# Pooled differences projected in the first stage, slot weights on VectorE, nine-slot quads: one layer of a hybrid pooling and state-space block on eight cores

## What was changed

- The 64 products of the pooled differences with the pooling half of the input projection leave the units of the third stage. They are accumulated in two banks of PSUM in the first stage, one `pool_step` for each block k, from weights in 32 loads of 256 KB. The differences stay in SBUF and the scaling by `gmul` is done there by ScalarE. The two banks are evicted early in the second pass, stored to HBM and loaded back as `pds`.
- The first pass holds two tiles of `u`, and the second pass computes six in full.
- The slot weights `W9_first` are computed by VectorE after `vertical(1)`, where GpSimd did it before it zeroed the second set of pads.
- In each quad, `slots` weights and reduces nine slots instead of ten. The tenth, the core's own states, is copied by ScalarE and no longer by VectorE. The sign changes of `cq` are folded into the operations that build `F`.

```diff
+MF = M1 - 1
...
-        pd_scr = scratch("pd_scr", [128, KT, len(WINDOWS), OWN])
+        pool_scr = scratch("pool_scr", [128, PW])
...
+        inv_bc = [nc.alloc_sbuf_tensor_at(f"inv_bc{i}", [128, 2, OWN], f32, offset=hi_row(KT - 4 + i) + 4096) for i in range(2)]
+        pdif_row = {b: nc.alloc_sbuf_tensor_at(f"pdif_row{b}", [128, 2, 2 * TOK], f32, offset=hi_row(4 * b + 2)) for b in (0, 2)}
...
-        UNITS = [("z", n // 4, n % 4) for n in range(8)] + [("pool", i, h) for i in range(2) for h in range(2)]
-        UNITS += [("z", n // 4, n % 4) for n in range(8, KT)] + [("pool", i, h) for i in range(2, 4) for h in range(2)]
-        UNITS += [("pool_turn", 0, 0), ("pool_mix", 0, 0), ("branch_turn", 0, 0)]
+        UNITS = [("z", n // 4, n % 4) for n in range(KT)] + [("pool_turn", 0, 0), ("pool_mix", 0, 0), ("branch_turn", 0, 0)]
...
-        BANKS1 = [((0, 0), (1, 0), (6, 0)), ((2, 0), (3, 0), (6, 256)), ((4, 0), (5, 0), (7, 0))]
-        W_TILES = 8 + 4 * (NM - M1 + 1)
+        BANKS1 = [((0, 0), (1, 0), (6, 0)), ((2, 0), (3, 0), (6, 256))]
+        W_TILES = 8 + 4 * (NM - MF)
...
+                sp.dma_start(w_raw1[j % 3][:, :, :], a["w_ssm1"][j, :, :, 0:128 * MF]).then_inc(sm(f"w1_loaded{j % 3}"), 16)
+
+            def pool_load(first, last):
+                for p in range(first, last):
+                    if p == 0:
+                        sp.wait_ge(sm("tables_stored"), 16 * 2)
+                    if p >= 3:
+                        sp.wait_ge(sm("w_pl_used"), p - 2)
+                    src = a["w_pool"][2 * (p % 2):2 * (p % 2) + 2, p // 16, :, PGW * (p // 2 % 8):PGW * (p // 2 % 8 + 1)]
+                    sp.dma_start(w_pl[p % 3][:, :].rearrange("p (i c) -> p i c", i=2), src.rearrange("i p c -> p i c")).then_inc(sm(f"w_pl_loaded{p % 3}"), 16)
+
+            pool_at = {22: (0, 3), 35: (3, 4), 37: (4, 6), 39: (6, 8), 43: (8, 11), 51: (11, 12), 53: (12, 14), 55: (14, 16), 59: (16, 19)}
...
+                if u == AT["z", 2, 0]:
+
+                    sp.wait_ge(sm("gate_summed"), 1)
+                    sp.wait_ge(sm("pool_stored"), 16 * 2)
+                    sp.dma_start(pds[:, :], pool_scr).then_inc(sm("pds_loaded"), 16)
...
-                mm = u_step(k, m, (w_hi1[j % 2][:, k % 2, cut], w_lo1[j % 3][:, k % 2, cut]), (0, 1, 2) if m < 2 else (0, 1))
-                if k % 2 == 1 and m == M1 - 1:
+                mm = u_step(k, m, (w_hi1[j % 2][:, k % 2, cut], w_lo1[j % 3][:, k % 2, cut]))
+                if k % 2 == 1 and m == MF - 1:
...
+            def pool_step(k):
+
+                if k % 4 == 0:
+                    pe.wait_ge(sm("dif_scaled"), k // 4 + 1)
+                for half in range(2):
+                    p = 2 * k + half
+                    pe.wait_ge(sm(f"w_pl_loaded{p % 3}"), 16 * (p // 3 + 1))
+                    for i in range(2):
+                        mm = pe.matmul(ps[:, 4 + half, PGW * i:PGW * (i + 1)], pooled(k)[:, 2 * half + i, :], w_pl[p % 3][:, PGW * i:PGW * (i + 1)],
+                                       start=k == 0 and i == 0, stop=k == KT - 1, skip_group_check=True)
+                    mm.then_inc(sm("w_pl_used"), 1)
...
-                    if b > 1 and k % 4 > 0:
-                        if b == 2 and k == 1:
-                            pe.wait_ge(sm("rstd_evicted"), 1)
-                            pe.wait_ge(sm("pT_evicted"), 4)
-                        u_steps1(4 * (b - 2) + k // 4, k % 4 - 1)
+                    if b == 2 and k == 0:
+                        pe.wait_ge(sm("rstd_evicted"), 1)
+                        pe.wait_ge(sm("pT_evicted"), 4)
+                    if b > 1 and k % 2 == 0 and k < 8:
+                        pool_step(4 * (b - 2) + k // 2)
+                    if b > 1 and k % 2 == 1:
+                        u_steps1(4 * (b - 2) + k // 4, k // 2 % 2)
...
-            for k in range(8, 16):
-                for m in range(M1):
-                    u_steps1(k, m)
+            for b in range(2, 4):
+                for n in range(8):
+                    if n < 4:
+                        pool_step(4 * b + n)
+                    u_steps1(4 * b + n // 2, n % 2)
...
-                    mm = u_step(4 * kq + kk, m, (w_hi2[t % 2][:, kk, :], w_lo2[t % 3][:, kk, :]), (0, 1, 2) if m >= M1 else (2,))
+                    mm = u_step(4 * kq + kk, m, (w_hi2[t % 2][:, kk, :], w_lo2[t % 3][:, kk, :]))
...
+                act.wait_ge(sm("mod_ready"), b + 1)
+                act.wait_ge(sm("dif_ready"), b + 1)
+                for k in range(4 * b, 4 * b + 4):
+                    d = pooled(k)
+                    e = act.activation(d, d, ACT.Copy, scale=gmul[:, k, 0:1])
+                e.then_inc(sm("dif_scaled"), 1)
...
+            def pool_evict(i):
+                if i > 0:
+                    act.wait_ge(sm("pool_stored"), 16)
+                act.activation(pool_out[:, :], ps[:, 4 + i, :], ACT.Copy).then_inc(sm("pool_evicted"), 1)
+                act.wait_ge(sm("pool_evicted"), i + 1)
+                act.dma_start(pool_scr[:, PW // 2 * i:PW // 2 * (i + 1)], pool_out[:, :]).then_inc(sm("pool_stored"), 16)
...
+            def own_states(q):
+
+                if q % QB == 0 and q > 0:
+                    act.wait_ge(sm("hs_ready"), q // QB)
+                act.wait_ge(sm("s_read"), q + 1)
+                g0 = GQ * (q % QB)
+                for rows, way in ((slice(0, 64), slice(None)), (slice(64, 128), slice(None, None, -1))):
+                    own = ps[rows, 0:GQ, 2 * NPAST * OC:2 * NC].rearrange("p g (ri c) -> p g ri c", ri=2)
+                    e = act.activation(Sown[rows, g0:g0 + GQ, :, :], own[:, :, :, way], ACT.Copy)
+                e.then_inc(sm("own_copied"), 1)
...
-            def scale_dif(i):
-                act.wait_ge(sm(f"dif_loaded{i % 2}"), 16 * (i // 2 + 1))
-                for k in range(KT):
-                    e = act.activation(dif[i % 2][:, k, :], dif[i % 2][:, k, :], ACT.Copy, scale=gmul[:, k, 0:1])
-                e.then_inc(sm("dif_scaled"), 1)
...
+            def slot_weights():
+
+                dve.tensor_copy(AP[:, 0, :, :], pw[:, 0, :, :])
+                link(dve.tensor_copy(AP[:, 1, :, :], step[:, :, :]))
+                powers(AP, NPAST - 1, atmp)
+                for k in range(NOTH):
+                    for rows, p in ((slice(0, 64), NOTH - 1 - k), (slice(64, 128), k)):
+                        e = TS(W9_first[rows, NCTX + k, :, :], AP[rows, p, :, :], omask[rows, k:k + 1], None, ALU.mult)
+                link(e)
+                for s in range(NCTX):
+                    link(TS(W9_first[:, s, :, :], AP[:, 0, :, :], csel[:, s, 0:1], None, ALU.mult))
+                    for p in range(1, NPAST):
+                        link(STT(W9_first[:, s, :, :], AP[:, p, :, :], csel[:, s, p:p + 1], W9_first[:, s, :, :], ALU.mult, ALU.add))
+                dve.sem_inc(sm("weights_ready"), 1)
...
             vertical(1)
+            slot_weights()
             difference(0)
             for b in range(4):
                 for k in range(4 * b, 4 * b + 4):
                     if k % 2 == 0:
                         w_lo(k // 2, w_raw1, w_hi1, w_lo1)
                     h_low(k)
-                    if b < 2:
-                        normalize(k + 8, k + 9)
+                    if b < 1:
+                        normalize(2 * k + 8, 2 * k + 10)
...
-                TS(cq[:, c, :, 1, :], cq[:, c, :, 1, :], -1.0, None, ALU.mult)
-                link(TS(cq[:, c, :, 2, :], cq[:, c, :, 0, :], -1.0, None, ALU.mult))
...
-                for ri, e0, e1 in ((0, 0, 1), (1, 1, 2)):
-                    TT(t0, cb(e0), qb(0), ALU.mult)
-                    link(TT(t1, cb(e1), qb(1), ALU.mult))
-                    link(TT(F[:, s, :, ri, :].rearrange("p g (j h) -> p g j h", j=JP), t0, t1, ALU.add))
+                f_re, f_im = (F[:, s, :, ri, :].rearrange("p g (j h) -> p g j h", j=JP) for ri in range(2))
+                TT(t0, cb(0), qb(0), ALU.mult)
+                link(TT(t1, cb(1), qb(1), ALU.mult))
+                link(TT(f_re, t0, t1, ALU.subtract))
+                TT(t0, cb(1), qb(0), ALU.mult)
+                link(TT(t1, cb(0), qb(1), ALU.mult))
+                link(STT(f_im, t0, -1.0, t1, ALU.mult, ALU.subtract))
...
-                src = ps[:, 0:GQ, 0:2 * NC].rearrange("p g (s c) -> p g s c", c=OC)
-                t0, t1 = (TV[:, i, :].rearrange("p (g s c) -> p g s c", g=GQ, c=OC) for i in range(2))
-                wr, wi = (WT[:, GQ * q:GQ * (q + 1), i, :].unsqueeze(2).broadcast_to([128, GQ, 2 * NSLOT, OC]) for i in range(2))
+                src = ps[:, 0:GQ, 0:2 * NPAST * OC].rearrange("p g (s c) -> p g s c", c=OC)
+                t0, t1 = (TV[:, i, 0:GQ * 2 * NPAST * OC].rearrange("p (g s c) -> p g s c", g=GQ, c=OC) for i in range(2))
+                wr, wi = (WT[:, GQ * q:GQ * (q + 1), i, :].unsqueeze(2).broadcast_to([128, GQ, 2 * NPAST, OC]) for i in range(2))
...
-                g0 = GQ * (q % QB)
```

(97 more changed lines are left out.)

124 lines of the change are left out of this document (60 added, 64 removed).

## The program it belongs to

```python
h  = rmsnorm(x, norm_g) * (1 + scale) + shift       # adaLN from c: three blocks of 2048
hc = rmsnorm(ctx, norm_g) * (1 + scale_c) + shift_c # 256 context tokens
proj = h @ in_w                                     # 2048 -> 4096
u_pool, u_ssm, z = proj[..., :1024], proj[..., 1024:2048], proj[..., 2048:]
# pooling: 4 channel groups g of 256, 2D box means of size 2/4/8/16 on a grid 64 wide
pool_out[g] = ((box_mean(u_pool[g], w[g]) - u_pool[g]) @ pool_w[g]) * pool_scale
# state space: 64 groups of 16 channels, 64 complex states each, forward and backward,
# started from the states that the context leaves (hs_cf, hs_cb)
hs_f, hs_b = s5_scan(u_ssm, ..., hs_cf), s5_scan(u_ssm, ..., hs_cb, reverse=True)
y = gelu(readout(hs_f) + readout(hs_b) + d_skip * u_ssm)
y1, y2 = split(y @ glu_w + glu_b)
branch = concat([pool_out, y1 * sigmoid(y2)]) * silu(z)
x = rmsnorm(x + gate * (branch @ out_w), final_g)
```

## The kernel as it stood

| | |
|---|---|
| time of three runs, median (lowest to highest) | 881.08 us (879.53 to 902.8) |
| the profiled execution, its own time | 884.69 us |
| its span on the slowest core (all cores) | 882.5 us (861.8 to 882.5) |
| TensorE busy | 662.1 us (75%) |
| VectorE busy | 551.8 us (63%) |
| ScalarE busy | 188.4 us (21%) |
| GpSimd busy | 353.0 us (40%) |
| bytes moved by DMA | 173.23 MB, mean 196 GB/s |

### Its profile

How to read it: one execution, slowest core, us unless ns; L and a number is a source line. 1 busy time by engine, 2 the same in 40 slices (tenths; PEclk the granted TensorE clock), 3 DMA queues, 4 the chain that set the end, 5 groups by cost and what they waited for, 6 DMA issues and landing times.

```text
span 882.5 us, 9957 instructions; the slowest of 8 cores (861.8 to 882.5 us)
## 1 busy us (share of the span) xinstructions
PE 662.1 (75%) x3752; PEld 443.6 (50%) x3752; DVE 551.8 (63%) x695; ACT 188.4 (21%) x365; POOL 353.0 (40%) x420
## 2 busy tenths in 40 slices
PE   2545449595897999999555567956796597998994
PEld 0011016354686778888433336933674496663442
DVE  6979389796434345421276899999869999400004
ACT  3611043525442111111000023111023212001011
POOL 0099568293600000000457848872967475000000
PEclk9975559897988999999778777786768687866998
DMA  8979996882136887735979898699657744934991
GB/s 223 316 209 297 269 284 198 258 244 92 65 84 182 209 196 224 215 95 102 206 161 225 247 213 208 178 220 205 203 133 196 229 93 131 331 76 163 301 322 48
DMA packets 93641, 173.23 MB, mean 196 GB/s; under 512 B 26645, under 2 KB 54293, under 8 KB 92569
## 3 DMA queue, kind: packets, MB, share of 16 engines
q1 hardware_dynamic: 60330, 154.17, 62.9%
q10 hardware_dynamic: 32000, 12.07, 6.5%
q0 software_dynamic: 1264, 6.36, 1.9%
HBM read 155.20 MB, written 13.17 MB: 191 GB/s over the span
## 4 chain that ended last, share of the span: by engine, by line
PE 32%; DVE 28%; DMA 17%; POOL 7%; SPq 4%; issue 4%; ACTq 3%; ACT 3%; DVEq 0%; POOLq 0%
PE ps L632 5%; PE ps L477 5%; PE ps L478 5%; PE ps L479 5%; DMA gate_w<-in_ada_gate 4%; PE ps L622 3%; DMA cq<-in_c_cols_q 2%; SPq L329 2%; DMA X<-u_scr 2%; DMA gate_row<-in_gate_bias 2%; ACTq L874 2%; DVE TV L1236 2%; DMA w<-in_w_z 2%; DVE v_run L1123 2%; POOL W_first L1411 2%
## 5 line engine op out<-in xcount | busy, mean ns | idle before, releaser
L477 PE MATMUL ps<-h,w_hi 128*128 128x512 f32 (+1 forms) x384 | 145.2, 378 | 33.6 <-DVE h L1158 23.6
L478 PE MATMUL ps<-h,w_hi 128*128 128x512 f32 (+1 forms) x384 | 141.5, 368 | 0.0
L479 PE MATMUL ps<-h,w_lo 128*128 128x512 f32 (+1 forms) x384 | 140.2, 365 | 0.0
L477 PEld LDWEIGHTS ps<-h,w_hi 128*128 128x128 f32 x384 | 75.6, 197 | 60.2 <-issue 26.4
L582 PE MATMUL ps<-w,h_own 128*128 128x512 f32 x128 | 72.4, 717 | 13.3 <-DMA w<-in_w_z 13.3
L479 PEld LDWEIGHTS ps<-h,w_lo 128*128 128x128 f32 x384 | 75.3, 196 | 12.0
L478 PEld LDWEIGHTS ps<-h,w_hi 128*128 128x128 f32 x384 | 75.7, 197 | 10.9
L510 PE MATMUL ps<-ada_buf,cs 128*2 128x256 f32 x512 | 51.5, 505 | 34.1 <-DMA ada_buf<-in_ada_mod 28.3
L1187 DVE SCALAR_TENSOR_TENSOR gate_acc<-gate_w,cs,gate_acc 128x1024 f32<-128x1024 f32 x30 | 38.5, 1285 | 59.4 <-DMA gate_w<-in_ada_gate 59.3
L645 PE MATMUL ps<-X,E 128*128 128x160 f32 x256 | 46.1, 343 | 34.8 <-DMA X<-u_scr 16.3
L1466 POOL MEMSET BZ<- 128x768 f32 x1 | 0.7, 733 | 171.1 <-PE ps L479 171.1
(11 more groups left out here) (244 smaller groups left out, 1271.1 us busy)
## 6 DMA issues: line engine op xcount, KB each, us to landing
ada_buf<-in_ada_mod SPq DMA_DIRECT2D x64, 512.0 KB, 6.7
gate_w<-in_ada_gate SPq DMA_DIRECT2D x32, 512.0 KB, 5.5
w<-in_w_z SPq DMA_DIRECT2D x32, 512.0 KB, 13.7
w<-in_out_w SPq DMA_DIRECT2D x32, 512.0 KB, 11.8
x_in<-in_xT SPq DMA_DIRECT2D x8, 1280.0 KB, 19.2
PT<-p_scr SPq DMA_DIRECT2D x16, 512.0 KB
BT<-in_b_rows SPq DMA_DIRECT2D x16, 512.0 KB
w<-in_w_pool SPq DMA_DIRECT2D x16, 512.0 KB, 9.4
```

Source lines behind the costliest of these rows:

```text
L477: pe.matmul(dst, wh, ah, start=start, stop=False, skip_group_check=True)
L478: pe.matmul(dst, wh, al, start=False, stop=False, skip_group_check=True)
L479: return pe.matmul(dst, wl, ah, start=False, stop=stop, skip_group_check=True)
```

## Expected

VectorE was taken to bound the quad stage, busy 248 of 272 us. With the first pass's gain cancelling the second pass's cost, 881 - 29 + 1 = 853 us, range 837 to 870 us.

## Timing with the edit

New time over old: 1.0252, so slower.

The changed kernel took 901.84 us (900.61 to 905.73), the kernel before, run again beside it, 887.03 us (879.53 to 902.8). The ratio is 1.0252 with a 95% interval of 1.0197 to 1.0307: slower by 2.5%, where 853 us were forecast. The profiled execution took 900.61 us, with a span of 898.8 us on its slowest core, core 6.

A forecast was written before the change was run, and what follows sets the result against it.

The forecast's parts named there:

- The first pass was forecast to end 8 to 12 us earlier: First pass: GpSimd no longer waits for slot weights and `pdif` stores, so TensorE's 24 us idle can shrink, cancelling the second pass.
- The fp32 products: First pass: three-product work changes for fp32 work of about the same size, plus 7 us.
- The weight loads in front of the modulation loads: Strongest way to miss: one queue held up, first pass no earlier, TensorE pays 29 us before 425 us; about 880 us.
- The slot weights were to stand in VectorE's way for 13 us: First pass: computing slot weights on VectorE takes some 13 us, counted against the expected gain.
- The second pass was forecast at 12 us more: Second pass: 96 added matmuls of 512 columns cost 22 us, 10 us of TensorE idle time is filled; net 12 us.
- direct waits for gate loads: Between 268 and 320 us TensorE idles 10 us waiting for gate loads, which the added matmuls fill.
- The quads were forecast at 29 us less: Quad stage: 29 us of the 34 us taken from VectorE count, since waits for `cq` and `X` remain.
- 34 us of VectorE work: Quads: sign changes, own-state copies, a tenth of the reductions and of two multiplications leave VectorE, about 34 us.
- has room for the copies: Quad stage: ScalarE, busy for 51 us, can take over the copies of the own states.

## Afterwards

### Why the prediction was wrong

The kernel became slower by 2.5% (ratio 1.0252, interval 1.0197 to 1.0307) because the first pass ends 22.1 us later, at 283.6 us and not at 261.5 us (by its last product of `h` on TensorE, medians of cores 4 to 7), where it was forecast to end about 10 us earlier. Two new waits make it so. The differences of two batches lie in the rows where `h` of blocks 2, 3, 10 and 11 must go, so ScalarE stands until TensorE has used them, for 16.9 and 10.4 us on core 6 and for 23.2 to 27.2 us together on cores 4 to 7. And the 32 weight loads, through three buffers in the one queue of SyncE, hold up the modulation loads, whose last product moved from 201.6 to 218.9 us. With the rows not held the first pass ended at 265.1 us, with the weights loaded only three times at 269.5 us, with both at 255.2 us. The second pass (+13.4 us), the quads (-16.4 us) and the rest (-1.6 us) then make up the difference of 17.5 us in the span. Against a forecast of 28 us less that is some 45 us too much: 32 us are the first pass, 13 us the quads.

- **The first pass was forecast to end 8 to 12 us earlier, because GpSimd no longer waits for slot weights and for stores.** This is the step that failed, by some 32 us: what the borrowed rows and the weight loads make wait was put at nothing in the sum, and it came to 28.4 us. The gain itself was there, though smaller: with both waits taken away the first pass ended 6.3 us earlier than in the kernel before. The start of the pass gave none of it. The first product of `h` starts at 130.7 us in the changed kernel and at 129.6 us in the kernel before (medians of cores 4 to 7): in both, ScalarE has the modulation of the second batch ahead of it, and that waits for its loads. In the third batch of the kernel before, ScalarE wrote `h` straight after the modulation; only in the fourth did it wait long for the differences, 8.73 us on core 0 (below, ScalarE's timeline) and 10.2 to 10.8 us on cores 4 to 7:

```profile
206.73 1.58 ACT L764 ACTIVATE ada_row<-ps 2x256 f32<-2x256 f32 x4 [24.76 <-PE ps L510]
...
211.28 1.76 ACT L792 ACTIVATE h<-x_in,mod,gmul 128x256 fp32r<-128x256 f32 x2
...
238.42 1.73 ACT L792 ACTIVATE h<-x_in,mod,gmul 128x256 fp32r<-128x256 f32 x2 [8.73 <-DVE pdif L1154]
```

- **The prediction priced the move by work, and not by what it makes wait.** The fp32 products were counted at 7 us more in the first pass. With both waits taken away TensorE had 15.7 us to do behind the last `h`, as in the kernel before, so nothing of that shows at the end of the pass. The new wait of ScalarE, ahead of `h` of blocks 2 and 10, for TensorE's use of the differences, does not occur in the prediction; alone it is worth 18.5 us. The weight loads in front of the modulation loads were seen, but only as the way in which the gain might be missed, at about 880 us; alone they are worth 14.1 us.
- **The slot weights were to stand in VectorE's way for 13 us.** They took VectorE from 98.2 to 114.7 us on core 4, 16.6 us, but the first product of `h` starts only 1.2 us later, so VectorE had that time to spare.
- **The second pass was forecast at 12 us more; it was 13.4 us.** This term was of the right size: 22 us for the added work, less 10 us of gaps that it fills. In the changed kernel 820 of the 864 products of this pass took 159.6 us without a gap, so a tile takes 28.0 us and the 0.8 tile added 22.4 us, of which 9.0 us went into gaps. TensorE's gaps were not direct waits for gate loads, as the prediction has it: on core 0 of the kernel before, from 262 to 330 us, TensorE waited 9.8 us for `w_lo`, the low part of the weights, which needs their high part `w_hi`, and ScalarE waited 47.3 us for the loads that `w_hi` is made from.
- **The quads were forecast at 29 us less, for 34 us of VectorE work; they were 16.4 us less.** VectorE did not bound them alone. With only the quad part of the change in the kernel before, its busy time fell from 250 to 206 of 270 us on one core and the quads took 316.2 us, not less than the 312.7 us before. With only the projections moved (the changed kernel with the old quads put back) they took 316.5 us. A busy share of 91% beside waits for `X`, `cq` and the weights was read as the one limit. The gain needed both halves. Its size is less sure than its sign: the kernels with a wait of the first pass taken away have the same quads as the changed kernel, and took 296.9 to 303.7 us for them where it took 296.3 us. That two limits lay close together is the reading that fits; in the first of these kernels TensorE also waited 19.8 us on one core for the copies of the own states on ScalarE, and no run took that away there.
- **ScalarE "has room for the copies."** By busy time it had, but it takes its instructions in order, and the copy for the first quad of a batch must wait until VectorE has joined the batch before. TensorE waited 10.9 to 26.4 us for it on each of cores 4 to 7. Putting the copies back on VectorE did not shorten the quads, though (301.9 us against 296.3 us), so this wait was not what kept them from 29 us less. The Trainium skill, in "PSUM — Partial Sum Buffer", section "Engine vs sequencer instructions", says that the queues of ScalarE, VectorE and GpSimd are strict FIFO. By that rule the stop at `h` of block 2 also holds all that stands behind it, and the trace agrees: for 16.85 us ScalarE ran nothing.

What stays open is how much of the 14.1 us of the weight loads is their place in the queue and how much their traffic, and which wait in the quads bounds them now. The kernels with a wait taken away leave out 29 weight loads or a part of the differences, so their times are not those of a whole kernel. A correct placement of the differences outside the rows of `h`, and another order of the loads, were not tried; the experiments show the price of the waits, and not a way around them.

### What to carry to other kernels

When work moves into a stage with idle time, first list the new waits that it brings, each buffer that it borrows and each load that it puts into a shared queue, and ask who stands behind them; here the first pass was given work for TensorE's idle time, and it ended 22 us later, though the work itself cost this pass nothing that the runs show. A borrowed buffer is dear when its next writer feeds the chain, as its release is tied to all that stands in front of the last reader in its engine's program. Where two resources are near their limit, the relief of one may be worth nothing until the other is relieved too: cost each half of such a change by itself. And take as the end of a stage an instruction that has the same work behind it in both kernels: the start of the gate sum would have put 9 us of the second pass down to the first.

### What the runs showed of the hardware

The same VectorE instruction took 0.76 or 1.70 us, depending on what GpSimd was doing at the time. Two stretches of core 6 of the changed kernel (start, us, instruction):

```profile
637.85 1.77 POOL L1527 TENSOR_TENSOR TG<-BT,PT 128x512 f32<-128x512 f32 x1
638.53 1.70 DVE L1293 TENSOR_TENSOR F<-TV 128x576 f32<-128x576 f32 x1
...
754.32 0.76 DVE L1293 TENSOR_TENSOR F<-TV 128x576 f32<-128x576 f32 x1
754.43 0.83 POOL L1541 TENSOR_TENSOR BZ<-tb 128x64 f32<-128x64 f32 x1
```

Of the 16 executions of this instruction on this core, the two that started beside a multiplication of 512 elements on GpSimd took 1.70 us; eleven took 0.76 us, five of them with GpSimd at rest and six beside short instructions of it. The Trainium skill, in "SBUF — State Buffer", section "SBUF: two separate sides", says that VectorE and GpSimd share one pair of ports as an exclusive lock, taken for a whole instruction by a VectorE instruction with two SBUF inputs (against a GpSimd instruction that reads SBUF) or by GpSimd, while the other blocks. The first pair of lines comes near that: GpSimd ends 1.09 us after the start of VectorE's instruction, and 1.09 and 0.76 us make 1.85 us, where 1.70 us were measured. No run here took GpSimd's work away to test it. It matters for the reading of the quads: if the rule holds, part of VectorE's busy time there is waiting.
